# Two-layer decoder trunk on eight cores: chunks of the residual stream moved by quarters

### What is the reference?

```python
h = x
for i in range(2):
    h = h + 0.5 * swiglu(rms_norm(h, norm_ffn_a[i]), ...)      # D_FF = 2816
    hn = rms_norm(h, norm_mix[i])
    # layer 0: indexer top-k attention (8 heads) beside differential attention (4 heads)
    # layer 1: dilated sliding-window mixture (16 heads)
    h = h + (even_mixer(hn, ...) if i == 0 else odd_mixer(hn, ...))
    h = h + 0.5 * swiglu(rms_norm(h, norm_ffn_b[i]), ...)
    gate = sigmoid(rms_norm(h, norm_ple[i]) @ ple_gate[i])
    h = h + gate * (p[i] @ ple_proj[i])
return rms_norm(h, final_norm)

def swiglu(h, wg, wu, wd): return (silu(h @ wg) * (h @ wu)) @ wd
def apply_rope(x, cos, sin):   # on q and k of every mixer
    x1, x2 = split(x, 2);  return concat([x1*c - x2*s, x2*c + x1*s])
```

### What was edited?

Each `X`, `HS` and `HL` of 2 MB becomes four steps of a quarter (two feature blocks, 0.5 MB). The h stores of a half are no longer in the projections: each quarter stands in the down steps, behind the pair of `D` that makes it (and behind the first four parts of the next one). The quarters of the loads stand in the projection, one every nine entries or so. In E1 the four squares of chunk 2 go between the rows as well, and `IL` from behind entry 31 to behind entry 71. Each quarter of a load has a semaphore of its own. DVE's product of a `G` waits for a user of the overlaid bytes only if its own tile f lies there.

```diff
--- before.py
+++ after.py
@@ -80,7 +80,7 @@
                     yield from due
                     due = []
             if dd % 2:
-                due = [("SQ", nxt, c, d2)]
+                due = [("SQ", nxt, c, d2)] + ([("HS", c, l, d2)] if ab == 0 else [])
             elif d2 == 3 and c == b:
                 yield from norm_end(nxt, a)
     yield from due
@@ -148,11 +148,23 @@
         yield s
         yield from spill.get(n, ())
     if h == 0:
-        yield from first_norm(2)
         yield from norm_end(0, 2)
     yield from even_values(h, b)
     if h == 0:
         yield from first_norm(3)
+
+
+def quarters(step, *at):
+
+    return {n: [step + (q,)] for q, n in enumerate(at)}
+
+
+def joined(*spills):
+    out = {}
+    for x in spills:
+        for n, of in x.items():
+            out.setdefault(n, []).extend(of)
+    return out
 
 
 def first_norm(c):
@@ -359,8 +371,8 @@
     yield from start_steps()
     yield from gate_steps(0, 0, 0, second_norm(), ((0, 0), (1, 0), None, (0, 1), (1, 1), (2, 0), (3, 0), (2, 1), (3, 1)))
     yield from down_steps(0, 0, 0, 1)
-    yield ("HS", 0, 0)
-    yield from even_proj(0, late_norm(1, 0), {8: [("HS", 1, 0), ("X", 2)], 31: [("IL", 0)], 40: [("X", 3)]})
+    yield from even_proj(0, late_norm(1, 0), joined(quarters(("X", 2), 0, 9, 18, 27), quarters(("X", 3), 36, 45, 54, 63),
+                                                    quarters(("SQ", 0, 2), 40, 49, 58, 67), {71: [("IL", 0)]}))
     yield from weave(gate_steps(0, 0, 1, late_norm(0, 1)), search_steps(0))
     yield ("RING", (0, 1, 2))
     yield ("BL", 0, 0)
@@ -369,8 +381,8 @@
     yield from spread(down_steps(0, 0, 1, 1), run, 0.05, 0.98)
     yield ("RING", (0, 1, 2, 3))
     yield ("QL", 0)
-    yield from spread(even_proj(1, late_norm(1, 1), {8: [("HS", 3, 0)], 31: [("IL", 1)], 40: [("HL", 0, 0)], 49: [("HL", 1, 0)],
-                                                     80: [("MBL", 0)]}, [("HS", 2, 0)]), tail + list(topk_groups(0)), 0.07, 0.94)
+    yield from spread(even_proj(1, late_norm(1, 1), joined(quarters(("HL", 0, 0), 9, 18, 27, 36), {40: [("IL", 1)]},
+                                                            quarters(("HL", 1, 0), 45, 54, 63, 72), {80: [("MBL", 0)]})), tail + list(topk_groups(0)), 0.07, 0.94)
     yield from weave(chain(wout_steps(0, 0, 2), gate_steps(0, 1, 0, late_norm(2, 0)), down_steps(0, 1, 0, 3),
                            ple_steps(0, 0, 4, late_norm(3, 0)), gate_steps(1, 0, 0, late_norm(4, 0))), search_steps(1))
     yield ("RING", (0, 1, 2))
@@ -379,8 +391,8 @@
     run, tail = parted(diff_groups(1), ("BV", 3, 3, 15))
     yield from spread(down_steps(1, 0, 0, 5), run, 0.05, 0.99)
     yield ("RING", (0, 1, 2, 3))
-    yield from spread(odd_proj(0, late_norm(5, 0), {8: [("HS", 1, 1)], 36: [("HL", 2, 0)], 45: [("HL", 3, 0)], 71: [("MBL", 1)]},
-                               [("HS", 0, 1)]), tail + list(topk_groups(1)), 0.0, 0.95)
+    yield from spread(odd_proj(0, late_norm(5, 0), joined(quarters(("HL", 2, 0), 9, 18, 27, 36), quarters(("HL", 3, 0), 45, 54, 58, 63),
+                                                           {71: [("MBL", 1)]})), tail + list(topk_groups(1)), 0.0, 0.95)
     yield from wout_steps(0, 1, 2)
     yield ("OL", 0, 0)
     yield ("OL", 0, 1)
@@ -391,8 +403,8 @@
     yield from ple_steps(0, 1, 4, late_norm(3, 1))
     yield from gate_steps(1, 0, 1, late_norm(4, 1))
     yield from down_steps(1, 0, 1, 5)
-    yield from odd_proj(1, late_norm(5, 1), {8: [("HS", 3, 1)], 36: [("HL", 0, 1)], 45: [("HL", 1, 1)], 71: [("MOL", 0)]},
-                        [("HS", 2, 1)])
+    yield from odd_proj(1, late_norm(5, 1), joined(quarters(("HL", 0, 1), 9, 18, 27, 36), quarters(("HL", 1, 1), 45, 54, 58, 63),
+                                                  {71: [("MOL", 0)]}))
     yield ("OL", 1, 0)
     yield ("OL", 1, 1)
     yield from wout_steps(1, 0, 6)
@@ -400,8 +412,9 @@
     yield ("RING", (0, 1))
     yield from spread(down_steps(1, 1, 0, 7), odd_groups(1), 0.0, 0.97)
     yield ("RING", (0, 1, 2, 3))
-    yield ("HL", 2, 1)
-    yield ("HL", 3, 1)
+    for c in (2, 3):
+        for q in range(4):
+            yield ("HL", c, 1, q)
     yield ("MOL", 1)
     yield from ple_steps(1, 0, 8, late_norm(7, 0))
     yield from wout_steps(1, 1, 6, late_norm(8, 0))
@@ -425,6 +438,7 @@
         self.bank = {}
         self.h = {}
         self.hfree = {}
+        self.stored = {}
         self.hn = {}
         self.hnfree = {}
         self.tile = {}
@@ -464,6 +478,7 @@
         return self.next("main", self.ring)
 
 
+TILE_FREE = {"rp": range(12), "st0": range(12, 16), "st1": range(12, 16), "sva": range(21, 22), "out0": range(3, 19), "out1": range(3, 19)}
 SEARCH_DONE = ("sc", "tp", "mk", "ia", "an", "ng", "bp", "bs")
 ATT_DONE = ("ev", "em", "af", "b3", "bs0", "bs1", "ml0", "ml1", "ml2", "ml3")
 ROWS_DONE = ("st0", "st1", "sva", "svb", "svo0", "svo1", "svo2", "svo3")
@@ -542,29 +557,27 @@
             A.up(f"w{s[1] % NSLOT}", s[2], by=16)
             A.tile[s[2]] = s[1] % NSLOT
         elif k == "X":
-            c = s[1]
-            A.at[("slotfree",) + s] = A.hfree.get(c % 2, [])
-            A.up(f"x{c}", s, by=16)
-            for d in range(8):
-                A.h[c, d] = (f"x{c}", 16)
+            c, q = s[1:]
+            A.at[("slotfree",) + s] = A.hfree.get(c % 2, []) + A.stored.get(c % 2, [])
+            v = A.up(f"x{c}_{q}", s, by=16)
+            A.h[c, 2 * q] = A.h[c, 2 * q + 1] = (f"x{c}_{q}", v)
         elif k == "IN":
             for c in (0, 1):
                 for q in range(4):
                     A.up(f"x{c}_{q}", s, by=32)
                     A.h[c, 2 * q] = A.h[c, 2 * q + 1] = (f"x{c}_{q}", 32)
         elif k == "HS":
-            c = s[1]
-            A.at[("h",) + s] = [A.h[c, d] for d in (1, 3, 5, 7)]
-            A.hfree[c % 2] = A.hfree.get(c % 2, []) + [(f"hs{c}", A.up(f"hs{c}", s, by=16))]
+            c, _, q = s[1:]
+            A.at[("h",) + s] = [A.h[c, 2 * q + 1]]
+            A.stored[c % 2] = [(f"hs{c}", A.up(f"hs{c}", s, by=16))]
         elif k == "HL":
-            c = s[1]
-            sl = slot_of(6 if s[2] else 0, c)
-            A.at[("slotfree",) + s] = list(A.hfree.get(sl, []))
+            c, l, q = s[1:]
+            sl = slot_of(6 if l else 0, c)
+            A.at[("slotfree",) + s] = A.hfree.get(sl, []) + A.stored.get(sl, [])
             A.at[("h",) + s] = (f"hs{c}", A.now(f"hs{c}"))
             A.mark(s, *ATT_DONE, "om", "os0", "os1")
-            v = A.up(f"hl{c}", s, by=16)
-            for d in range(8):
-                A.h[c, d] = (f"hl{c}", v)
+            v = A.up(f"hl{c}_{q}", s, by=16)
+            A.h[c, 2 * q] = A.h[c, 2 * q + 1] = (f"hl{c}_{q}", v)
         elif k == "SQ":
             gi, c, k2 = s[1:]
             A.at[("h",) + s] = [A.h[c, 2 * k2], A.h[c, 2 * k2 + 1]]
@@ -1523,7 +1536,8 @@
                     dve.wait_ge("sg", n)
                     dve.wait_ge("mm", V("mm", s))
                     for name in ACT_FREE:
-                        dve.wait_ge(name, N(name, s))
+                        if f in TILE_FREE[name]:
+                            dve.wait_ge(name, N(name, s))
                     tt(actt[:, f, (c % 2) * 512:(c % 2) * 512 + 512], sg[(n - 1) % 2][:], bank(A.bank[s][1]),
                        ALU.mult).then_inc(sems["gu"], 1)
                 elif k == "D" and s[6] == 7:
@@ -1839,15 +1853,16 @@
                 elif k == "X":
                     for name, v in A.at[("slotfree",) + s]:
                         sp.wait_ge(name, v)
-                    c = s[1]
-                    dma(H[c % 2][:], xT.rearrange("(q p) t -> p q t", p=128)[:, :, c * 512:(c + 1) * 512], f"x{c}")
+                    c, q = s[1:]
+                    dma(H[c % 2][:, 2 * q:2 * q + 2, :], xT.rearrange("(q p) t -> p q t", p=128)[:, 2 * q:2 * q + 2, c * 512:(c + 1) * 512],
+                        f"x{c}_{q}")
                 elif k == "HS":
-                    c = s[1]
+                    c, _, q = s[1:]
                     for name, v in N("h", s):
                         sp.wait_ge(name, v)
-                    dma(hs_d[c], H[c % 2][:], f"hs{c}")
+                    dma(hs_d[c][:, 2 * q:2 * q + 2, :], H[c % 2][:, 2 * q:2 * q + 2, :], f"hs{c}")
                 elif k == "HL":
-                    c = s[1]
+                    c, _, q = s[1:]
                     sl = slot_of(6 if s[2] else 0, c)
                     for name, v in N("slotfree", s):
                         sp.wait_ge(name, v)
@@ -1855,7 +1870,7 @@
                         for name in ATT_DONE + ("om", "os0", "os1"):
                             sp.wait_ge(name, N(name, s))
                     sp.wait_ge(*N("h", s))
-                    dma(H[sl][:], hs_d[c], f"hl{c}")
+                    dma(H[sl][:, 2 * q:2 * q + 2, :], hs_d[c][:, 2 * q:2 * q + 2, :], f"hl{c}_{q}")
                 elif k == "RT":
                     h = s[2]
                     sp.wait_ge("mm", N("mm", s))
```

### Where does the old version spend its time?

The page is one execution under the profiler, slowest core; times in us unless marked ns, Lnnn a source line. Parts: engine busy times, 40 slices in busy tenths (PEclk is TensorE's granted clock), DMA queues, the critical chain, the costliest instruction groups (busy, mean ns, idle before and its releaser), DMA issues.

```text
span 3419.6 us, 39997 instructions; the slowest of 8 cores (3398.8 to 3419.6 us)
## 1 busy us (share of the span) xinstructions
PE 3042.5 (89%) x15216; PEld 1286.7 (38%) x15216; DVE 1706.8 (50%) x2567; ACT 1402.6 (41%) x1874; POOL 630.2 (18%) x832
## 2 busy tenths in 40 slices
PE   7998798978799989999777899989997799988997
PEld 2443233323234434433222344534443344543442
DVE  2116697459689968523356422653117323655114
ACT  2111365544366655566534422752110214763114
POOL 0010132111112241111000110341020101233014
PEclk9999899989899999999889999999999999999998
DMA  7449344265433334423423453525359644546432
GB/s 137 75 71 217 88 78 87 59 140 168 88 61 67 71 59 80 107 42 79 107 83 100 91 108 73 143 45 99 71 90 227 162 80 89 158 135 136 74 67 75
DMA packets 165934, 341.01 MB, mean 100 GB/s; under 512 B 62576, under 2 KB 82800, under 8 KB 163696
## 3 DMA queue, kind: packets, MB, share of 16 engines
q0 software_dynamic: 55456, 190.41, 32.9%
q1 hardware_dynamic: 110288, 148.05, 13.5%
HBM read 465.88 MB, written 62.91 MB: 155 GB/s over the span
## 4 chain that ended last, share of the span: by engine, by line
PE 63%; DVE 17%; ACT 7%; DMA 6%; issue 4%; SPq 1%; POOL 1%; ACTq 0%; DVEq 0%; POOLq 0%
PE pp L1087 63%; DVE hn L1485 5%; DVE t L1482 3%; ACT eX L1332 2%; DVE stg L1572 2%; DVE mk L1490 2%; DVE I L1485 2%; DMA vs<-vos 1%; SPq L1823 1%; DMA vO<-vs 1%; DVE act L1482 1%; DMA fm_s<-stg 1%; DVE eX L1482 1%; ACT eO L1332 1%; ACT L1332 1%
## 5 line engine op out<-in xcount | busy, mean ns | idle before, releaser
L1087 PE MATMUL pp<-hn,w 128*128 128x512 bf16 x7232 | 1671.0, 388 | 97.2 <-DVE ptmp L1482 25.3
L1087 PEld LDWEIGHTS pp<-hn,w 128*128 128x128 bf16 x7232 | 699.2, 99 | 1012.9 <-issue 137.3
L1087 PE MATMUL pp<-act,w 128*128 128x512 bf16 x2816 | 670.3, 381 | 9.8 <-DVE act L1482 8.0
L1482 DVE TENSOR_TENSOR act<-sg,pp 128x512 bf16<-128x512 f32 x352 | 240.6, 686 | 669.0 <-PE pp L1087 641.4
L1332 ACT ACTIVATE sg<-pp 128x512 f32<-128x512 f32 x416 | 247.2, 596 | 778.1 <-PE pp L1087 774.6
L1332 ACT ACTIVATE eX<-pp 128x1024 bf16<-128x1024 f32 (+3 forms) x296 | 282.1, 953 | 340.6 <-PE pp L1087 339.3
L1087 PEld LDWEIGHTS pp<-act,w 128*128 128x128 bf16 x2816 | 249.1, 98 | 319.7 <-issue 54.1
L1332 ACT ACTIVATE sq<-h 128x1024 bf16<-128x1024 f32 x144 | 151.1, 1055 | 452.0 <-DVE h L1485 236.9
L1485 DVE SCALAR_TENSOR_TENSOR hn<-h,gsb,rstd 128x512 bf16<-128x512 f32 x256 | 187.4, 803 | 95.9 <-ACT rstd L1332 95.9
L1485 DVE SCALAR_TENSOR_TENSOR I<-rb,WI,I 128x512 f32<-128x512 f32 (+3 forms) x280 | 191.8, 685 | 24.1 <-ACT rb L1332 16.7
L1485 DVE SCALAR_TENSOR_TENSOR h<-pp,h 128x512 f32<-128x512 f32 x128 | 88.2, 689 | 212.6 <-PE pp L1087 211.7
(11 more groups left out here) (109 smaller groups left out, 2309.2 us busy)
## 6 DMA issues: line engine op xcount, KB each, us to landing
w<-ffn_a_wg POOLq DMA_DIRECT2D x44, 512.0 KB, 5.4
w<-ffn_a_wu POOLq DMA_DIRECT2D x44, 512.0 KB, 7.7
w<-ffn_b_wg POOLq DMA_DIRECT2D x44, 512.0 KB, 5.3
w<-ffn_b_wu POOLq DMA_DIRECT2D x44, 512.0 KB, 7.3
w<-ffn_a_wd POOLq DMA_DIRECT2D x32, 512.0 KB, 6.5
hs<-h SPq DMA_DIRECT2D x8, 2048.0 KB, 8.8
h<-hs SPq DMA_DIRECT2D x8, 2048.0 KB, 10.4
w<-ffn_b_wd POOLq DMA_DIRECT2D x32, 512.0 KB, 6.4
```

Source lines behind the costliest of these rows:

```text
L1087: return pe.op(eng.matmul(out, lhsT=lhsT, rhs=rhs, start=start, stop=stop))
L1482: return dve.op(eng.tensor_tensor(out=out, in0=a, in1=b, op=op))
```

### What were the times without the change?

| | |
|---|---|
| profiled execution | 3421.17 us |
| its span, slowest core (3) | 3419.6 us |
| spans of the 8 cores | 3398.8 to 3419.6 us |
| PE busy | 3042.5 us (89%), 15216 matmuls |
| DVE / ACT / POOL busy | 1706.8 (50%) / 1402.6 (41%) / 630.2 us (18%) |
| chain of waits by engine | PE 63%, DVE 17%, ACT 7%, DMA 6% |
| DMA queues | 190.41 MB by POOL (software), 148.05 MB by SP |

### What was expected?

TensorE was busy 3042.5 of 3419.6 us; the gain was sought in DMA and SP-issue waits around projections. 9 + 13 + 3 - 1 - 2 = 22 us off 3421.2 gives 3399.2, plus 2.5: 3402 us, range 3385 to 3418.

### Faster or slower?

About level: a run takes 0.46% less time than it did.

| | before | after |
|---|---|---|
| median, first comparison | 3426.8 us (9 runs) | 3414.6 us (9 runs) |
| ratio, 95% interval | | 0.9954 [0.9939, 0.9969] |
| median, second comparison | 3437.2 us (14 runs) | 3410.2 us (9 runs) |
| ratio, 95% interval | | 0.9930 [0.9905, 0.9954] |
| spans of the 8 cores, profiled | 3398.8 to 3419.6 us | 3378.9 to 3413.1 us |

The change makes the kernel faster by 0.46% and, on the other occasion, 0.70%: 15.8 and 24 us. The forecast was 3402 us in a range of 3385 to 3418, 22 us of gain. Runs in which the cores of a die show a lower granted clock are left out of the ratios but not of the medians of runs, and the last row takes every core of every run on a die whose four cores all have a granted clock of 0.953 or more (96 spans before, 56 after). That row says what the change does to one core, 25.0 us, without the maximum over eight that makes the metric.

What follows compares the result with a forecast made beforehand.

Steps and rivals of the forecast that it cites:

- E1: Projection of the even layer's first half: 9 us gained in the rope rows and 13 us up to the first gate.
- O2: Projection of the odd layer's second half: 0.5 MB ahead of the tables loses 2 us, bounds -5 and +2.
- E2: Projection of the even layer's second half: no 2 MB store before the masks, 3 us gained, bounds -3 and +6.
- O1: Projection of the odd layer's first half: 0.5 MB ahead of the tables, partly hidden by attention, loses 1 us.
- E1, the rows: Rope rows of E1: row-store stalls fall from 18.4 us, tables 0.9 late; 9 us gained, bounds 5 and 18.
- All relief: Rival, E1's rows: the 4 MB behind row 0 delayed it too, all 18.4 us go, 3393 us; chance 0.17.
- E1, to the gate: Last rope row to first gate product: earlier squares and a narrower va_s wait gain 13 us, bounds 5 and 14.
- R + 10.5 to R + 13: First gate product's time after R, DVE's end of the rows in E1, instead of R + 23.9.
- the last h quarter ... costs 1.8: In E2, the last h-store quarter, now ahead of QA's load and the rope tables, costs 1.8 us.
- Slower: Rival: last h quarter ahead of the tables costs E1, E2 and O2 17.7 us each, 3450 us; chance 0.05.
- Engines full: Rival: DMA engines are full, stalls pass to other rows, rope rows and E2 gain 0, 3414 us; chance 0.14.
- The gate wait only changes its name: Rival, E1's gate: the wait moves to ACT's queue or the QI load, 5 instead of 13, 3410 us; chance 0.07.

Runs made afterwards that it cites:

- e4: The changed kernel with its h stores by quarters, but x and h loaded in whole 2 MB chunks at their old places: 3414.8 us median, ratio 0.9946.
- e3: The changed kernel with the last quarter of the half's h store behind the first values instead of ahead of the rope tables: fastest of four 3395.7 us, no ratio.
- e7: The same kernel as e3, run again: fastest of six 3391.7 us, ratio to before 0.989 [0.9751, 1.0028].
- e6: On top of e3, the rope tables wait for the last residual with no quarter ahead of them: 3440.8 us, one run.
- e1: The changed kernel, but each gate product again waits for every user of the overlaid bytes: 3416.6 us median, ratio 0.9950.
- g3: The same kernel as g1, run again beside the changed kernel: 3395.4 us median, ratio to before 0.9881.
- g1: On top of e3, the rope tables are loaded behind the second of eight parts of the last down product: ratio to before 0.9890, fastest run 3378.9 us.
- e5: On top of e3, the third quarter of the last chunk, made long before, is the last ahead of the rope tables: 3408.6 us, one run.
- e2: The changed kernel, but the four squares of chunk 2 stand again behind the last rope row of E1: 3406.4 us median, ratio 0.9913.

### Why the prediction came out as it did

The time is in the range, on both occasions. The gain of E1 and the loss of O2 have the forecast's sign; those of E2 and O1 do too, but they are no larger than the spread of a repeat. The terms against the table:

| term | forecast | measured, first / second profile |
|---|---|---|
| E1 in all | +22 | +22.3 / +21.6 |
| E2 | +3 | +0.8 / +0.8 at its start |
| O1 | -1 | -1.0 / -0.9 |
| O2 | -2 | -5.8 / -4.2 |

**E1, the rows: right, by a balance that was partly luck.** In the forecast's cut, at DVE's end of the rows (2.3 us before `hn` in before, the median over the cores), start and rows went from 104.8 to 92.7: 12.1 us, forecast 9, bounds 5 to 18. The profile of the slowest core, from which all was read, is the odd one of eight: it alone waited for row 0 (5.80); the other seven had one long wait, 11 to 14 us, for row 1 behind the 4 MB, and up to 5.5 later. Over the eight cores the waits for row stores were 12.8 to 18.4 us and are 0 to 4.6. The place was named rightly in four cores (row 0's store, 4.1 to 4.6 us there), but the size, 8.5, was not, and in the other four row 0 lands in time (one of them, shown above, waits 3.11 for row 1). The term "6.8 us it took before", from va_s's landing to row 0's, was mis-sized, because it is of one core: the median of the eight is 4.3 us before, and with the quarter of x in line 6.2 and 5.4 in the two profiles of after, 1 to 2 us for the quarter. The rival *All relief* was right for half of the cores, though not by its reason: in e4 a 2 MB load goes out right behind row 0, and row 0 is waited for no longer (2.5 to 3.4 us in three cores, not at all in five). On the other side the tables: forecast 0.9 us late, found 3.9 and 1.6 in two cores, next to nothing in six, and up to 10.0 in one core of the second profile. The 1.7 us that the start is longer in the median are not the tables. They lie ahead of the first rope product, in the first values' 64 matmuls: 9.88 us on core 3 of after, where the granted clock has means of 0.80 and 0.77 from 268 to 276 us, between its levels of 1.2 and 2.4 GHz, and 8.19 on core 0 at 1.00. Two cores before and four after have the longer form; that the change makes it likelier isn't shown.

**E1, to the gate: right mechanism, 3 us less.** From the end of the rows to the product 23.3 us became 12.9, 10.4 gained for 13 forecast. R + 12.9 is the late end of the "R + 10.5 to R + 13" that was worked out, and I had taken the nearer. What is late next is, as said, ACT's queue: the product's wait of 7.04 us ends with the silu. Not counted was that the last combinations are 2 us shorter without POOL's sums beside them, which stands in the rows. So 12.1 in the rows and 10.4 to the gate stand for the forecast's 9 and 13: two misses of about 3 us that cancel, and that is luck.

**E2: the failed step is "the last h quarter ... costs 1.8".** The mask's landing fell from a median 7.9 us to 2.3, more than the 3.7 counted, and the store's 1.5 us of issue is gone. But vb_s takes 3.2 us longer to issue and va_s 2.4. e3 takes the quarter out and both come back. So the quarter costs over 5 us of SP's issuing here, and not its bytes at 1.8 us; of DVE's wait for the mask it costs 3.0 against e3 and 1.0 against e7.

**O2: the same step.** -2 was forecast with a bound of -5, -4 to -6 measured. At the start it is 6 to 7 us, of which 1 to 3 come back in the rows, where the h transfers are cut. e3 and e7 show that the quarter ahead of the tables makes it: without it O2 starts in 34.8 and 37.4 us, about the 36.1 of before. I had written "I count the work, 1.8 us, and not 3 us of later start". e6 suggests that the later start does cost, 1.9 us above e7 and 4.5 above e3, where a repeat differs by 2 to 3. My reading of the rest, which no run takes apart: with wait and bytes in front SP loses its head start over POOL's weight loads, and then the tables, the values and the weights contend for the same DMA engines, which the earlier trace rows showed 0.90 busy at E1's start; the lost time is paid again at each wait behind it. The first store of values in O2 landed 10.5 to 29.7 us after issue, median 22.9. My mark for "wrong" was over 27, and two cores pass it. The 23.25 that the mark started from is of one core, too: over the eight cores before it was 8.1 to 25.6, median 9.4. The rival *Slower* priced this mechanism at 17.7 us a place, from the tables' own pace, and it is 5 to 8.

The Trainium skill (DMA: Bandwidth & Descriptors, Anatomy of one DMA) fits about 2.0 us fixed on each DMA of GpSimd's queue, by which I had estimated 10 us less gain. E1, which has two of the five transfers, gained its 22 us in full; at O2 the price of one quarter was above bytes and fixed part together (5 to 8 against 3.8). The runs fit neither figure. The 1.8 us are the pace of large transfers one behind the other, and the 2.0 a fit for each DMA on another queue; neither counts what the small transfers behind the quarter lose.

**The whole.** The places give 16.3 us in the first profile and 17.3 in the second; one core gained 25.0 over many runs, the slowest core 15.8 and 24. Medians of stretches don't add, and where the rest lies, in the medians or in the steps between the places, stays open. The slowest core of a run of after is also not the one that gained least from the change: in the first profile cores 0 and 1 lost 12 us in the odd attention, told below.

Of the rivals, *Engines full* and *The gate wait only changes its name* are excluded: the first by the stalls of E1, in after and in e4, the second by e1.

### To carry to other kernels

A transfer in front of a projection can cost more than its bytes at the queue's pace (here 5 to 8 us against 1.8), since everything behind it in its queue starts later: look at how long the issues of the small transfers behind it take, and put the tables ahead of it. A wait on shared bytes is worth narrowing if the next thing that ends behind it is 7 us earlier, and that next thing has to be worked out. Read the stalls on all eight cores before sizing a term: the slowest core's three waits were the pattern of no other core, and the landings of row 0 and of O2's first value store had been read from it alone.

### What did the runs show of the hardware?

**Slow stretches of the odd attention often come in neighbouring cores.** From about 2100 to 2245 us the vO loads of core 1 in after take 9.9 us in the median and those of core 3 7.7, with no edit near; before, the eight cores have 8.0 to 8.8. After, cores 1 and 3:

```profile
vO<-vs SPq DMA_DIRECT2D x6, 384.0 KB, 9.9
...
vO<-vs SPq DMA_DIRECT2D x6, 384.0 KB, 7.7
```

The stretch takes 145.6 and 147.2 us on cores 0 and 1, 131.4 and 131.7 on cores 2 and 3; in the second profile of the same kernel it is cores 6 and 7 (145.0 and 148.3), in g3 cores 2 and 3 (147.1 and 147.2), in before 4 and 5 (138.7 and 140.5). Two cores of a pair (0 and 1, 2 and 3, and so on) are slow together in these, and which pair it is changes from run to run. It is no rule: in g1 core 6 takes 143.9 us and core 7 136.7. No experiment took a pair apart, so what the two share, loads or clock, stays open.

**A pair's clock can stay low for 100 us.** In e3, e5, e6, e7 and g1 one or two pairs took 289.5 to 291.2 us for the gates behind E1 that take 270 to 272 elsewhere. Windows of g1 (us, busy PE, PEld, DVE, ACT, POOL, granted clock, DMA share, GB/s), first core 0, then core 2:

```profile
500.00:540.00 40.00, 38.24 (x181) 16.63 (x184) 37.30 (x80) 23.21 (x38) 12.74 (x31) 1.00 0.30 59
540.00:580.00 40.00, 32.16 (x139) 13.27 (x140) 14.27 (x35) 14.88 (x22) 5.13 (x14) 0.83 0.45 101
580.00:620.00 40.00, 39.52 (x175) 14.47 (x177) 13.16 (x25) 20.36 (x29) 4.65 (x9) 0.81 0.41 86
620.00:660.00 40.00, 39.52 (x172) 14.59 (x174) 17.71 (x27) 22.22 (x31) 9.10 (x10) 0.81 0.41 92
...
540.00:580.00 40.00, 33.86 (x163) 14.27 (x163) 12.47 (x27) 16.92 (x22) 3.70 (x8) 0.87 0.34 92
580.00:620.00 40.00, 39.57 (x208) 15.52 (x207) 16.99 (x30) 23.19 (x33) 7.64 (x11) 1.00 0.50 100
620.00:660.00 40.00, 40.00 (x211) 15.92 (x210) 18.67 (x30) 24.40 (x35) 12.41 (x13) 1.00 0.55 125
```

Both cores have a gap of PE in 540 to 580. Core 2 is back at 1.00 (2.4 GHz) behind it; core 0 has a mean of 0.81 between the two levels of 1.2 and 2.4 GHz, busy 39.52 of 40 us, for two more windows, and runs 172 to 175 matmuls a window instead of 208 to 211. The stretch is 18 to 21 us longer than on the other six cores, and this pair is the slowest of the run. It was in none of the profiles of before, after, e1, e2, e4 and g3; whether the edits of e3 and its kin make it likelier stays open. g3, the same kernel as g1, didn't show it.

**DVE beside POOL.** Two combinations take 1.29 us alone and 3.04 while POOL sums squares (e2, above).
